# Thirty-two of 64 normed blocks transposed by DMAs from ScalarE in a two-layer encoder trunk

### What is the reference?

```python
def rms_norm(x, g):
    xf = x.astype(jnp.float32)
    y = xf * lax.rsqrt(jnp.mean(xf * xf, axis=-1, keepdims=True) + RMS_EPS)
    return y.astype(x.dtype) * g
...
def swiglu(h, w_gate, w_up, w_down):
    return (jax.nn.silu(h @ w_gate) * (h @ w_up)) @ w_down
...
    h = x
    for layer in range(DEPTH):
        hn = rms_norm(h, norm_mix_pre[layer])
        if layer % 2 == 0:
            j = layer // 2
            m = even_mixer(hn, e_w_in[j], e_conv_w[j], e_conv_b[j], e_w_r[j], e_b_r[j],
                           e_w_i[j], e_b_i[j], e_lam[j], e_sc_conv_w[j], e_w_out[j])
        else:
            j = layer // 2
            m = odd_mixer(hn, o_w_in[j], o_pool_w[j], o_pool_scale[j], o_sg_norm[j],
                          o_sg_w[j], o_sg_b[j], o_w_out[j])
        h = h + rms_norm(m, norm_mix_post[layer])
        f = swiglu(rms_norm(h, norm_ffn_pre[layer]), w_gate[layer], w_up[layer], w_down[layer])
        h = h + rms_norm(f, norm_ffn_post[layer])
    return h
```

### What was edited?

Thirty-two of the 64 blocks skip the turn and the eviction; instead ScalarE issues one transposing DMA from the `WORKB` buffer to `XN`, in the second iteration after the block's projection. They are the blocks behind output projections, but for those of the first layer's first half (24), and the first four behind the first layer's down projections in each half (8). The buffer is given up when the DMA has landed, where it was given up when TensorE had read it. The DMA waits for the normed block and for the matmuls that read the old contents of that part of `XN`. Matmuls that read a tile of `XN` wait for the largest count of each semaphore under its four blocks, the evictions' or one for each block's DMA.

```diff
@@ -437,6 +439,8 @@
                 self.post3(it)
             if i >= 1:
                 self.pre2(its[i - 1])
+            if i >= 2:
+                self.turned_by_dma(its[i - 2])
             if i + ahead < len(its):
                 self.hload(its[i + ahead])
             if i >= lag:
@@ -445,7 +449,9 @@
             yield 1
         self.pre1(its[-1])
         self.pre2(its[-1])
+        self.turned_by_dma(its[-2])
         yield 1
+        self.turned_by_dma(its[-1])
         for it in its[len(its) - lag:]:
             self.turned(it)
             self.evicted(it)
@@ -454,7 +460,7 @@
     @staticmethod
     def item(what, l, half, b):
         last = what == "d" and l == 1
-        return Step(halves=False, what=what, l=l, half=half, b=b, normed=not last,
+        return Step(halves=False, by_dma=(what == "o" and (l, half) != (0, 0)) or (what == "d" and l == 0 and b < 4), what=what, l=l, half=half, b=b, normed=not last,
                     src="x" if what == "n" or (what == "o" and l == 0) else "h",
                     dst=None if what == "n" else ("out" if last else "h"),
                     post=POST_MIX if what == "o" else POST_FFN, pre=PRE_FFN if what == "o" else PRE_MIX)
@@ -555,7 +561,7 @@
         self.give_up(stored + (("xn", it.xv),), 2 * k, 2 * k + 1)
 
     def turned(self, it):
-        if not it.normed:
+        if not it.normed or it.by_dma:
             return
         it["ev"] = self.sig("xe")
         it["bank"], free = self.bank("tr", (("xe", it.ev),))
@@ -565,17 +571,35 @@
         self.give_up_b((("pe", it.pt),), 2 * j, 2 * j + 1)
 
     def evicted(self, it):
-        if not it.normed:
+        if not it.normed or it.by_dma:
             return
         self.add("evict", it=it)
-        self.xnv[(it.half, it.b)] = it.ev
+        self.xnv[(it.half, it.b)] = ("xe", it.ev)
+
+    def turned_by_dma(self, it):
+        if not it.by_dma:
+            return
+        self.turns[it.b] += 1
+        done = (f"tn{it.b}", 16 * self.turns[it.b])
+        self.add("dma_turn", it=it, read=("pe", self.xn_read.get((it.half, it.b // 4), 0)), done=done)
+        j = it.xt
+        self.give_up_b((done,), 2 * j, 2 * j + 1)
+        self.xnv[(it.half, it.b)] = done
+
+    def normed_blocks(self, half, blocks):
+        waits = {}
+        for b in blocks:
+            name, count = self.xnv[(half, b)]
+            waits[name] = max(waits.get(name, 0), count)
+        return tuple(waits.items())
 
     def gated(self, u, hc, tile, up):
         v = self.sig("up" if up else "silu")
         k, free = self.bank("f", (("up" if up else "silu", v),))
         pv = self.sig("pe")
         half = self.ffn_half
-        xv = max(self.xnv[(half, b)] for b in range(4 * tile, 4 * tile + 4))
+        xv = self.normed_blocks(half, range(4 * tile, 4 * tile + 4))
+        self.xn_read[(half, tile)] = pv
         self.add("gated", unit=u, hc=hc, tile=tile, up=up, half=half, bank=k, free=free, pv=pv, xv=xv, v=v,
                  sv=self.n["silu"])
         self.use(u)
...
@@ -1038,6 +1066,10 @@
                         act.wait_ge("ssq", it.sq1)
                     e.activation(out=xt(it.xt), in_=hst(it.slot), func=AF.Square,
                                  accum_out=STAT[:, it.st2, 0:1]).then_inc(sems["ssq"], 1)
+                elif k == "dma_turn":
+                    act.wait_ge("xn", s.it.xv)
+                    act.wait_ge(s.read[0], s.read[1])
+                    e.dma_start_transpose(out=XN[s.it.half][:, :, blk(s.it.b)], in_=xt(s.it.xt)).then_inc(sems[s.done[0]], 16)
                 elif k == "evict":
                     act.wait_ge("pe", s.it.pt)
                     e.activation(out=XN[s.it.half][:, :, blk(s.it.b)],
```

More of the change, by code:

```diff
@@ L127, in __init__ @@
         self.xnv = {}
+        self.xn_read = {}
+        self.turns = [0] * NB
         self.yv = {}
@@ L766, in odd @@
             s["VN"], s["VNf"] = self.tmpb(("pe", self.n["pe"]))
-            self.add("sp_v", s=s, unit=uv, xv=self.xnv[(half, b)])
+            self.xn_read[(half, b // 4)] = self.n["pe"]
+            self.add("sp_v", s=s, unit=uv, xv=self.normed_blocks(half, (b,)))
             self.use(uv)
@@ L855, in build_program @@
             sems[f"w{k}"] = st.enter_context(nc.semaphore(f"weights{k}"))
+        for k in range(NB):
+            sems[f"tn{k}"] = st.enter_context(nc.semaphore(f"turned{k}"))
         for k in range(NHST):
@@ L915, in tensor_program @@
                     pe.wait_through(s.free)
-                    pe.wait_ge("xe", s.xv)
+                    pe.wait_through(s.xv)
                     W = unit_view(s.unit, 256)
```

### What does the profiler show before the change?

How to read it: one execution, slowest core, us unless ns; L and a number is a source line. 1 busy time by engine, 2 the same in 40 slices (tenths; PEclk the granted TensorE clock), 3 DMA queues, 4 the chain that set the end, 5 groups by cost and what they waited for, 6 DMA issues and landing times.

```text
span 1338.2 us, 18796 instructions; the slowest of 8 cores (1331.3 to 1338.2 us)
## 1 busy us (share of the span) xinstructions
PE 1303.0 (97%) x6452; PEld 601.1 (45%) x6452; DVE 582.7 (44%) x806; ACT 503.1 (38%) x779; POOL 230.7 (17%) x509
## 2 busy tenths in 40 slices
PE   6899999999999999999999999999999999999997
PEld 2344444444444444444444444444444444444443
DVE  4888535666653355223462445323363322221122
ACT  5888446887542242221252242221143111111111
POOL 3323222000221130011131121011021102000000
PEclk9999999999999999999999999999999999999999
DMA  8899799535776459527487639826286629963032
GB/s 187 162 189 207 159 207 162 94 65 86 190 192 142 138 111 170 103 48 128 87 227 150 151 98 164 147 34 110 62 212 166 156 96 168 172 111 52 16 112 95
DMA packets 53231, 178.13 MB, mean 133 GB/s; under 512 B 6161, under 2 KB 6289, under 8 KB 52882
## 3 DMA queue, kind: packets, MB, share of 16 engines
q0 software_dynamic: 30672, 97.14, 46.4%
q1 hardware_dynamic: 22320, 79.73, 17.2%
q10 hardware_dynamic: 146, 0.05, 0.0%
HBM read 240.47 MB, written 33.55 MB: 205 GB/s over the span
## 4 chain that ended last, share of the span: by engine, by line
PE 87%; DMA 4%; DVE 4%; issue 2%; POOL 1%; ACT 1%; DVEq 0%; ACTq 0%; POOLq 0%; SPq 0%
PE psum L919 42%; PE psum L990 23%; PE psum L928 11%; PE psum L978 7%; DMA wring<-w_outs 2%; PE psum L958 2%; PE psum L1000 2%; DMA WORK<-hbuf 1%; DMA WORK<-x 1%; DVE WORKB L1214 1%; DVE psum L1182 1%; DVE WORK L1203 1%; POOL wring L1383 1%; DVE A L1286 0%; DMA VEC<-vecs 0%
## 5 line engine op out<-in xcount | busy, mean ns | idle before, releaser
L919 PE MATMUL psum<-XN,wring 128*128 128x512 bf16 x2816 | 632.2, 379 | 7.0 <-DVE A L1220 3.4
L919 PEld LDWEIGHTS psum<-XN,wring 128*128 128x128 bf16 x2816 | 273.3, 98 | 332.6 <-issue 10.2
L990 PE MATMUL psum<-wring,A 128*128 128x512 bf16 x1408 | 307.3, 379 | 0.0
L1220 DVE TENSOR_TENSOR A<-A,psum 128x512 bf16<-128x512 bf16 x176 | 120.2, 685 | 300.6 <-PE psum L919 299.6
L1048 ACT ACTIVATE A<-psum 128x512 bf16<-128x512 f32 x176 | 104.8, 597 | 370.2 <-PE psum L919 370.1
L928 PE MATMUL psum<-XN,wring 128*128 128x512 bf16 x896 | 209.8, 383 | 5.9 <-DMA wring<-e_in 4.2
L990 PEld LDWEIGHTS psum<-wring,A 128*128 128x128 bf16 x1408 | 137.1, 98 | 162.1
L1182 DVE TENSOR_TENSOR psum<-psum,GAIN 128x1024 f32<-128x1024 f32 x63 | 77.6, 1232 | 255.9 <-ACT WORKB L1022 255.9
L1022 ACT ACTIVATE WORKB<-psum 128x1024 bf16<-128x1024 f32 x63 | 64.5, 1023 | 325.0 <-PE psum L990 245.4
L1359 POOL TENSOR_SCALAR STAT<-STAT 128x1 f32<-128x1 f32 x143 | 31.8, 222 | 680.5 <-ACT WORKB L1022 509.7
L928 PEld LDWEIGHTS psum<-XN,wring 128*128 128x128 bf16 x896 | 86.1, 98 | 112.2 <-issue 13.7
(11 more groups left out here) (124 smaller groups left out, 611.3 us busy)
## 6 DMA issues: line engine op xcount, KB each, us to landing
wring<-w_gu POOLq DMA_DIRECT2D x88, 512.0 KB, 18.1
hbuf<-WORK SPq DMA_DIRECT2D x48, 512.0 KB, 5.7
WORK<-hbuf SPq DMA_DIRECT2D x48, 512.0 KB, 5.9
wring<-w_dn POOLq DMA_DIRECT2D x44, 512.0 KB, 7.7
WORK<-x SPq DMA_DIRECT2D x32, 512.0 KB, 8.8
wring<-e_in POOLq DMA_DIRECT2D x40, 256.0 KB, 12.4
wring<-w_outs POOLq DMA_DIRECT2D x20, 512.0 KB, 5.6
out<-WORK SPq DMA_DIRECT2D x15, 512.0 KB, 2.9
```

Source lines behind the costliest of these rows:

```text
L919: ins = e.matmul(ps(s.bank), lhsT=W[:, c, s.up * P:(s.up + 1) * P], rhs=XN[s.half][:, c, toks(s.tile)], start=(c == 0), stop=(c == KC - 1))
L990: ins = e.matmul(ps(it.pair + q), lhsT=A[:, it.b // 4, c, blk(it.b % 4)], rhs=W[:, c % 2, q * NT:(q + 1) * NT], start=(c == 0), stop=(c == ...
L1220: e.tensor_tensor(out=a, in0=a, in1=ps(s.bank), op=ALU.mult).then_inc(sems["up"], 1)
```

### How long did it take before?

| | before |
|---|---|
| time, median of 3 runs | 1338.56 us (1337.02 to 1339.01) |
| profiled execution | 1339.76 us, span of the slowest core 1338.2 us |
| spans of the 8 cores | 1331.3 to 1338.2 us |
| granted TensorE clock, mean | 0.998 to 0.999 |
| VectorE busy | 582.7 us (44%) |
| ScalarE busy | 503.1 us (38%) |
| GpSimd busy | 230.7 us (17%) |

### What did the forecast say?

The prediction took TensorE to bound the kernel, busy for 1303.0 of 1338.2 us. Its sum was 1338.6 - 14.1 (turns saved) + 2 (stalls) = 1326.5 us, range 1321 to 1350 us.

### Did it help?

The kernel now needs 2.8% more time.

The changed kernel takes 1377.98 us (median) against 1338.78 us before, measured beside it: a ratio of 1.0276, 95% interval 1.0251 to 1.0301. By the medians it is 39.2 us slower, by the ratio 37 us, where 12 us less was predicted. Ratios leave out runs with one die slowed by a lower clock or over 1.5% above the fastest of their kernel (here the longest of four, 1402.13 us; the fastest took 1371.01 us), while medians take in all runs unless the text says otherwise.

The account below looks back on a forecast made before the run.

Parts of the forecast that it names:

- The saving on TensorE: In TensorE's queue: one turn costs 0.44 us, so thirty-two fewer save 14.1 us, all on the path setting the end.
- the term for stalls: Beside output projections: transposes mostly fit, with a few stalls where weight loads crowd the queues; 2 us given back.
- The issue on ScalarE: ScalarE, busy for 38% of the span, gains the issue of the transposing DMAs; no row prices it, not counted.
- The held buffer: Beside output projections: one of four buffers stays held until its transpose lands; some 8 us available for issue and landing.
- The sentence on the other side: Behind 24 outputs, transposes hold ScalarE or DMA engines 1.5 us each: with late weights 36 us, about 1355 us; slower: 0.24.

### Why was the prediction wrong?

**The main cause.** Beside the output projections SyncE stores and loads 512 KB for each block, and the transposes that ScalarE issued on another hardware queue ran into these copies. In part of these stretches packets of transposes then crawled (126 ns each from 685 to 700 us on the slowest core, 19 ns where the copies were thin). The crawl reached TensorE in three ways: the issue of one transpose held ScalarE's queue for 15.65 us, and ScalarE, which works in order, could not free the banks that TensorE was to write; weights came late; and block buffers stayed held. With SyncE's copies for those blocks cut to 16 of 1024 columns and the order of all steps kept, the same 32 transposes from ScalarE were issued in at most 1.65 us and the kernel took 1325.66 us (ratio 0.9880), where the changed kernel took 1377.98 us (1.0276). With SyncE issuing all transposes, so that they share a queue with the copies, it took 1339.4 and 1340.4 us, where the kernel before took 1338.8 us. In the kernel before, 24 additional transposes that nothing waited for soon cost 5.1% from ScalarE (interval 3.8 to 6.4%) and 0.17% from SyncE, and plain copies of the same size and packets from ScalarE 0.01%, which is nothing within its interval.

**The saving on TensorE was right.** The prediction took 0.44 us for one turn from the start of the turn to the start of the matmul behind it, 14.1 us for 32. In the run with thin copies TensorE was busy for 1288.8 us against 1303.0 us, 14.2 us less. With only the eight blocks behind the down projections transposed by DMA the kernel was 3.3 us faster, where 8 x 0.44 = 3.5 us were due.

**The step that failed** is the term for stalls: "a transpose moves 256 KB, so I expect it to fit mostly", priced at 2 us. With 14 us saved and 37 us lost, the stalls and what came with them cost some 51 us. The prediction took the median landing of a plain store of twice the size, 5.7 us, for the time of a transpose. The median was no bad guess, 5.9 us on the slowest core, but the longest took 35.9 us, and it is the few long ones that stop TensorE. The time until a buffer is wanted again was put at 8 us. A plain copy was no measure for it: one of a constant array took, from the queue's share of the span, the DMA engines 0.021 x 1340.4 / 24 = 1.2 us, a transpose 0.042 x 1326.0 / 32 = 1.7 us where SyncE's copies were thin and 0.069 x 1382.3 / 32 = 3.0 us in the changed kernel. The 24 additional ones from ScalarE took 0.086 x 1414.8 / 24 = 5.1 us each.

**The issue on ScalarE was left without a price**, and the 38% busy share was named beside it. Undisturbed it is 1.23 us, about what the eviction took (1.01 us), and with thin copies it cost nothing that shows. A busy share says nothing of an issue of 15.65 us in an engine that works in order: on core 4 TensorE waited 17.2 us for SiLU evictions that had no such wait before. A further 15.0 us went to late weights of the down projection, which shows that the crawl also kept other queues back. Across the cores the loss does not follow the longest issue alone: 4.3 us and a span of 1336.3 us on core 6, 15.6 us and 1382.3 us on core 4, 18.7 us and 1364.9 us on core 3, but 3.4 us and still 1358.3 us on core 2.

**The clock was a term that the prediction did not have.** In the idle times TensorE's granted clock fell from 1.00 to its lower level and stayed there for some us after work came back. On core 3, which has a record of every matmul, TensorE was busy for 1300.2 us against 1288.8 us with thin copies, for the same matmuls, and idle for 64.7 against 37.2 us. So of the 38.9 us between these two spans, 27.5 are idle time and 11.4 the slower clock.

**The held buffer was the risk that was argued in detail**, with 8 us for issue and landing. It is real: ScalarE waited 25.1 us for it on core 4, and on core 2, whose longest issue was 3.4 us, 32.1 us; there TensorE idled 9.99 us behind one such wait of 7.90 us. It is not needed for the loss, as 24 transposes that hold no buffer cost some 68 us. With the issue moved to SyncE it is what ScalarE waits for, 31.0 us in eight waits. I read that as the place where the 14 us went, since with thin copies and short landings (at most 6.3 us) the wait is gone and the 14 us are there; that is argued and not shown, as more buffers were not tried.

**The sentence on the other side** named the mechanism, a transpose that holds ScalarE or the DMA engines for longer than a copy, with late weights. It gave it 1355 us and all ways to a slower kernel a chance of 0.24; the range ended at 1350 us. The mechanism was in view, and its size was guessed too small: 36 us against the saving of 14 us, where it was some 51 us.

**The Trainium skill** bears on this in two places. The Trainium skill's page "Advanced Engine Details and Errata", section "X-Bar Transpose (TRN2)", states that "TRN2 transpose DMAs are as fast as regular DMAs". The traces agree only for the shortest landing, 3.0 us for a transpose and 2.9 us for a plain copy of the same bytes. The DMA engines were busy for 1.7 us with such a transpose where SyncE's copies were thin and for 1.2 us with the plain copy, and for 3.0 to 5.1 us with a transpose from ScalarE beside full copies; the measurement decides. The Trainium skill's page "DMA: Bandwidth & Descriptors", section "Queues, rings and completion order", says that each DMA engine takes turns between the queues that have work, a packet at a time. That queues share engines agrees with the traces, as the weights moved 0.06 MB in the 15 us in which the transposes held 85.5%; turns alone do not account for the crawl, as plain copies in the same queue showed none of it.

**What stays open** is what in the DMA engines makes a transpose crawl beside copies of the other hardware queue, and when. Such copies alone do not always do it: on core 4 the first three transposes beside outputs (353 to 364 us) landed in 5.9 to 6.1 us and were issued in at most 1.52 us, while SyncE's copies ran and no weights did; the next two, a block later each, landed in 16.2 and 16.3 us. Behind down projections, where SyncE copies as much for each block but a block takes nearly twice as long, the eight transposes landed in at most 4.6 us in the kernel that had these alone. Whether the weights or the pace of the blocks make the difference was not tried. Both the second queue and the copied bytes go when the copies are thin, and with the issue on SyncE its moment moves by some us as well. That transposes and full copies get along in one queue, and thin ones in two, was measured; transposes kept apart in time from full copies of the other queue were not tried.

### What carries over to other kernels?

Before work is moved to a transposing DMA, look at what the other hardware queue carries in the same stretch, and do not put such a DMA beside that on the queue of an engine that others wait for. Here moving the issue to SyncE took the loss away but left no gain, and the free places were those behind the down projections (3.3 us for 8 blocks). An average (busy share, median landing) is no price for something that an in-order engine can stand in: ask for the longest, and for what stops meanwhile.

### What did the hardware show that was not expected?

- Issuing one transpose of 128x1024 in bf16 took 1.23 us at least from ScalarE's queue and a plain copy of the same array 0.60 us.
- The 24 additional transposes landed in a median of 22.8 us when ScalarE issued them beside SyncE's copies, and in 7.6 us when SyncE issued them.
- The granted clock of core 4 fell within the idle time of 9.94 us and came back after it: 1.00 from 676 to 680 us, 0.54 from 680 to 691 us, 1.00 from 691 to 697 us. Eight matmuls took 3.36 us there instead of 1.73 us, so that part of the loss is paid after the stall.
- Three transposes from ScalarE beside SyncE's copies landed in about 6 us each, and the next two in over 16 us: the crawl comes and goes.
